# Five groups of modulation vectors moved from VectorE to TensorE matmuls in the pauses of the layer norms

### Which function is being tuned?

```python
def layer_norm(x, g, b):
    xf = x.astype(jnp.float32)
    mu = xf.mean(-1, keepdims=True)
    var = jnp.square(xf - mu).mean(-1, keepdims=True)
    return ((xf - mu) * lax.rsqrt(var + LN_EPS) * g + b).astype(x.dtype)

def modulate(x, shift, scale):
    return x * (1 + scale) + shift

def deepnorm_residual(x, y, g, b):
    return layer_norm(DEEPNORM_ALPHA * x + y, g, b)

def adaln_modulation(cond, w_ada, b_ada):       # w_ada: 1024 x 9216
    return jnp.split(jax.nn.silu(cond) @ w_ada + b_ada, N_MOD, axis=-1)

def ffn_sublayer(x, shift, scale, gate, w_gu, w_down, g, b):
    y = swiglu(modulate(x, shift, scale), w_gu, w_down)
    return deepnorm_residual(x, MACARON_WEIGHT * gate * y, g, b)
...
        x = ffn_sublayer(x, *mods_lat[0:3], ...)
        ctx = ffn_sublayer(ctx, *mods_ctx[0:3], ...)
        ...
        x = deepnorm_residual(x, mods_lat[5] * o_lat, ln_g[layer, 1], ln_b[layer, 1])
        x = ffn_sublayer(x, *mods_lat[6:9], ...)
```

### Which lines change?

Five groups of 512 modulation values, (layer 0, groups 15 and 16; layer 1, groups 7, 16 and 17), leave the lists of `ada_vec`. Each gets eight plain fp32 matmuls of TensorE (`fill`): the condition columns are the stationary operand, a 128x512 piece of the weights, untransposed, the moving one, and the sum is a row in a PSUM bank. The pieces are loaded (`fill_load`) into the buffers of the next stage's low parts before the down or output projection, and the eight matmuls stand in `Sums.finish`: two ahead of the first column sum, one behind it, one ahead of the inverse, four behind the second spread. The first write of the next stage's tiles (`self.after`) waits for the last of them. Behind the next stage's first matmuls ScalarE copies the row out of PSUM, four small matmuls turn it into columns, and VectorE adds the bias. The norm that ends the last feed-forward stage has no such group; there the steps in `Sums.finish` go on to the registered generator, now 2+1+1+4 steps instead of 0+0+2+1+4, and the last stage has no `early` list any more.

```diff
-            gens, later, trickle, fillers, lower = [], [], [], [], []
+            gens, later, trickle, filler, filled, fillers, lower = [], [], [], [], [], [], []
...
                     bs, sfree, si = banks.get()
                     us = new()
+                    yield from fill(2)
                     yield "colsum", us, bs, [(accS, self.s)], n, sfree
+                    yield from fill(1)
                     c = yield from columns(n, [(accQ, self.q)])
...
                     mean = yield from spread(n, col[:, 0:nb], [("ln_mean", u)])
-                    yield from fill(2)
+                    yield from fill(1)
                     yield "inverse", u, col[:, 8:8 + nb], col[:, 4:4 + nb]
-                    yield from fill(1)
                     r = yield from root_spread(n, c)
                     yield from fill(4)
                     return mean, r
...
+            def fill_load(l, g, free):
+                bank, bfree, bi = banks.get()
+                for k in range(KD):
+                    if not signals.at:
+                        side.append([("ada_w", (l,), 128 * k, 128, 512 * g, 512, 0)])
+                    yield "fill_load", l, g, k, pos["a"], free
+                    pos["a"] += 1
+                for k in range(KD):
+                    filler.append(("fill", l, g, k, bank, bfree))
+                filled[:] = [l, g, bank, bi]
...
             def fill(n):
                 for _ in range(n):
-                    if fillers:
+                    if filler:
+                        yield filler.pop(0)
+                    elif fillers:
                         yield from advance(fillers[0])
+
+            def fill_end():
+                if not filled:
+                    return
+                l, g, bank, bi = filled
+                filled.clear()
+                row, rfree, ri = tmps.get()
+                yield "fill_row", l, g, row, bank, rfree
+                banks.give(bi, ("ada_row", l, g))
+
+                def turned():
+                    b, free, bi2 = banks.get()
+                    yield "fill_turn", l, g, row, b, free
+                    tmps.give(ri, ("ada_t", l, g))
+                    yield "ada_mod", l, g, 2, b
+                    banks.give(bi2, ("mod", l, g))
+
+                later.append(turned)
...
-                    t = yield from dual(m[:, 0:n], XM[k][0][:, 0:n], XM[k][1][:, 0:n], self.read[k])
+                    t = yield from dual(m[:, 0:n], XM[k][0][:, 0:n], XM[k][1][:, 0:n], self.read[k] + self.after)
...
                 norm = Norm(n, keep, g, b, nxt)
+                norm.after = [("fill", *filled[0:2], KD - 1)] if filled else []
                 yield from norm.chain(sums)
+                assert not filler
+                later.append(fill_end)
                 return norm.xs, norm
...
-            def ffn(f, n, xs, ms, ln, nxt, early=(), late=(), free=()):
+            def ffn(f, n, xs, ms, ln, nxt, early=(), late=(), free=(), gap=None):
...
+                if gap:
+                    yield from fill_load(*gap, [("up", f, KF - 1)])
                 gate = yield from gate_cols(l, 2 + 6 * j, 0.5)
...
-                    fillers.append(keys_between(1, srcm, [("attn_out", KD - 1)]))
+                    fillers.append(keys_between(1, srcm, [("ada_t", 1, 17)]))
...
                         both = yield from side_by_side([("out", i) for i in range(3)], [out_tile(i) for i in range(3)], srcs, T, heads)
                         cols_.give(hi, ("hscale", 1))
+                        yield from fill_load(0, 16, fm)
...
                 yield "sqrt_table",
+                yield from fill_load(1, 17, [("attn_in", 7)])
...
-            xs, ms = yield from ffn(0, T, xs, ms, ("ln_g00", "ln_b00"), ("ln_g00", "ln_b00", 0, 3, 4), todo[0:8], todo[8:12], [("ada", 0, 3)])
+            xs, ms = yield from ffn(0, T, xs, ms, ("ln_g00", "ln_b00"), ("ln_g00", "ln_b00", 0, 3, 4), todo[0:8], todo[8:11], [("ada", 0, 3)], (0, 15))
             xs, ms = yield from even_mixer(xs, ms)
-            xs, ms = yield from ffn(1, T, xs, ms, ("ln_g02", "ln_b02"), ("ln_g02", "ln_b02", 1, 0, 1), todo[12:19], todo[19:21], [("so", 7)])
-            xs, ms = yield from ffn(2, T, xs, ms, ("ln_g10", "ln_b10"), ("ln_g10", "ln_b10", 1, 3, 4), todo[21:27], todo[27:30], [("down", 1, KD - 1)])
+            xs, ms = yield from ffn(1, T, xs, ms, ("ln_g02", "ln_b02"), ("ln_g02", "ln_b02", 1, 0, 1), todo[13:19], todo[19:21], [("so", 7)], (1, 7))
+            xs, ms = yield from ffn(2, T, xs, ms, ("ln_g10", "ln_b10"), ("ln_g10", "ln_b10", 1, 3, 4), todo[22:27], todo[27:30], [("down", 1, KD - 1)], (1, 16))
             xs, ms = yield from odd_mixer(xs, ms)
-            xs, tsum = yield from ffn(3, L, xs, ms, ("ln_g12", "ln_b12"), None, todo[30:32], (), [("attn_out", KD - 1)])
+            xs, tsum = yield from ffn(3, L, xs, ms, ("ln_g12", "ln_b12"), None)
...
+            def fill_load(l, g, k, j, free):
+                a = j % 2 * HC
+                w.all(free, done)
+                sp.dma_start(B((KD + k) * T, T), W[n_main + j // 2][:, a:a + HC]).then_inc(*sig("fill_in", l, g, k, n=16))
...
+            def fill(l, g, k, bank, free):
+                if k == 0:
+                    w.all(free, done)
+                    w.wait_ge(*done("fill_in", l, g, KD - 1))
+                a = 96 + 4 * k
+                pe.matmul(bank, c4[:, a:a + 128], B((KD + k) * T, T), start=k == 0, stop=k == KD - 1).then_inc(*sig("fill", l, g, k))
+
+            def fill_turn(l, g, row, bank, free):
+                w.wait_ge(*done("ada_row", l, g))
+                w.all(free, done)
+                for q in range(4):
+                    ins = pe.matmul(bank[:, 2 * q:2 * q + 2], row[0:2, q * 128:(q + 1) * 128], P("ident")[0:2, 0:2], start=True, stop=True)
+                ins.then_inc(*sig("ada_t", l, g))
...
+            def fill_row(l, g, row, bank, free):
+                w.wait_ge(*done("fill", l, g, KD - 1))
+                w.all(free, done)
+                act.activation(row[0:2, :], bank[0:2, :], ACTF.Copy).then_inc(*sig("ada_row", l, g))
```

More of the change, by code:

```diff
@@ L755, in ffn @@
                 if early:
-                    at_, rows = (2 * KD * T + (2 * KF - 4) * T, 2 * KD * T + (KF - 4) * T) if n == T else (19456, 27904)
-                    slots = Rot([B(at_ + m * T, T) for m in range(4)])
+                    slots = Rot([B(2 * KD * T + (KF + m) * T, T) for m in range(KF - 4, KF)])
                     for i in range(4):
                         slots.give(i, *free)
-                    crow = [[B(rows + (2 * s + h) * T, T) for h in range(2)] for s in range(2)]
+                    crow = [[B(2 * KD * T + (KF - 4 + 2 * s + h) * T, T) for h in range(2)] for s in range(2)]
                     gens.append(ada_vec(2 * f, early, slots, crow, free, None))
@@ L1831, in store @@
                 sp.dma_start(OUT[:, k, 0:L], Xt[k][:, 0:L]).then_inc(*sig("stored", k, n=16))
-            run({f.__name__: f for f in (start, load, ada_load, cond_load, load_memory, store)})
+            run({f.__name__: f for f in (start, load, ada_load, cond_load, fill_load, load_memory, store)})
             w.wait_ge(*done("stored", KD - 1))
@@ L2154, in tensor_program @@
             run({f.__name__: f for f in (
-                tables, linear, by_token, ada, ada_raw, ada_turn, colsum, spread, gate_columns, tail_columns, turn_kv,
+                tables, linear, by_token, ada, ada_raw, fill, fill_turn, ada_turn, colsum, spread, gate_columns, tail_columns, turn_kv,
                 gram, gate_rows, unit_turn, q_decay, level_p, level_u, u_values, w_keys, scan_v, scan_s, scan_own, head_turn,
@@ L2379, in scalar_program @@
             run({f.__name__: f for f in (
-                tables, start, cond_silu, split_hi, dual, evacuate, ada_row, square, root, deviation, sqrt_table, first_scale, glu, ln_mod, ln_out, ln_update,
+                tables, start, cond_silu, split_hi, dual, evacuate, ada_row, fill_row, square, root, deviation, sqrt_table, first_scale, glu, ln_mod, ln_out, ln_update,
                 gates_in, gates_exp, gates_ratio, short_conv, conv_silu, conv_glu, z_silu, tail_columns, turn_kv, decay, unit_turn, q_decay,
```

### What did one profiled run look like?

One profiled execution on the slowest core, in us unless ns is written; L12 is line 12 of the kernel. 1 busy time (PEld: TensorE's weight loads), 2 busy tenths in 40 slices (PEclk: granted clock), 3 DMA queues, 4 the chain that ended last, 5 costly groups with the idle time before them and its releaser, 6 DMA issues.

```text
span 2668.8 us, 42825 instructions
## 1 busy us (share of the span) xinstructions
PE 2517.6 (94%) x16288; PEld 2181.9 (82%) x16288; DVE 1764.2 (66%) x3491; ACT 1225.4 (46%) x2323; POOL 667.8 (25%) x604
## 2 busy tenths in 40 slices
PE   8999998997879999999999998999989999999998
PEld 5777887886767877887888877889989889899898
DVE  5886587898777677366764456677654567746666
ACT  5223324661254423324333325765545577555674
POOL 1101112003213111122111113021235533655335
PEclk9999998998989999999999998999989999999999
DMA  7554451220002455343553432246534444444434
GB/s 273 172 194 146 142 193 60 80 87 2 2 1 79 166 174 179 132 140 103 172 188 112 166 121 88 87 150 229 186 131 143 148 140 132 166 142 143 143 127 143
DMA packets 119324, 359.04 MB, mean 135 GB/s; under 512 B 13136, under 2 KB 15312, under 8 KB 118736
## 3 DMA queue, kind: packets, MB, share of 16 engines
q1 hardware_dynamic: 119120, 356.30, 39.4%
HBM read 355.20 MB, written 1.05 MB: 133 GB/s over the span
## 4 chain that ended last, share of the span: by engine, by line
PE 71%; DVE 11%; ACT 6%; issue 4%; DMA 4%; POOL 2%; SPq 0%; DVEq 0%; ACTq 0%; POOLq 0%
PE ps L1861 19%; PE ps L1864 19%; PE ps L1862 19%; DMA ring<-w_stream 4%; ACT spl L2178 2%; DVE work L2443 1%; DVE big L2443 1%; DVE spl L2419 1%; DVE big L2635 1%; PE ps L2090 1%; PE ps L1918 1%; PE ps L1912 1%; PE ps L1873 1%; PE ps L1875 1%; PE ps L1874 1%
## 5 line engine op out<-in xcount | busy, mean ns | idle before, releaser
L1861 PE MATMUL ps<-bigr,spl 128*128 128x256 f32 (+1 forms) x3880 | 1325.4, 342 | 50.3 <-DVE spl L2419 22.8
L1864 PE MATMUL ps<-bigr,spl 128*128 128x256 f32 (+1 forms) x3880 | 1306.4, 337 | 4.4 <-POOL bigr L2898 4.0
L1862 PE MATMUL ps<-bigr,spl 128*128 128x256 f32 (+1 forms) x3880 | 1303.6, 336 | 0.0
L2419 DVE TENSOR_TENSOR spl<-ring,spl 128x512 fp32r<-128x512 f32 x840 | 663.3, 796 | 593.4 <-ACT spl L2178 589.3
L2178 ACT ACTIVATE spl<-ring 128x512 fp32r<-128x512 f32 x1024 | 629.9, 627 | 780.0 <-PE ps L1864 525.8
L1861 PEld LDWEIGHTS ps<-bigr,spl 128*128 128x128 f32 x3880 | 742.4, 191 | 150.4 <-issue 29.0
L1864 PEld LDWEIGHTS ps<-bigr,spl 128*128 128x128 f32 x3880 | 742.1, 191 | 86.1 <-POOL bigr L2898 10.8
L1862 PEld LDWEIGHTS ps<-bigr,spl 128*128 128x128 f32 x3880 | 742.9, 191 | 74.5 <-issue 1.7
L2898 POOL TENSOR_TENSOR bigr<-work,bigr 128x512 fp32r<-128x512 f32 (+1 forms) x200 | 210.4, 1056 | 928.6 <-ACT bigr L2182 928.6
L2893 POOL TENSOR_TENSOR spl<-ring,spl 128x512 fp32r<-128x512 f32 x184 | 250.0, 1360 | 285.1 <-ACT spl L2178 284.5
L2182 ACT ACTIVATE bigr<-work 128x512 fp32r<-128x512 f32 (+2 forms) x240 | 123.3, 517 | 256.3 <-DVE work L2503 164.4
(11 more groups left out here) (301 smaller groups left out, 2381.7 us busy)
## 6 DMA issues: line engine op xcount, KB each, us to landing
ring<-w_stream SPq DMA_DIRECT2D x512, 512.0 KB, 3.4
big<-w_stream SPq DMA_DIRECT2D x280, 256.0 KB, 3.0
big<-w_stream SPq DMA_DIRECT2D x16, 512.0 KB, 10.8
X<-x_t SPq DMA_DIRECT2D x2, 1024.0 KB, 13.7
cst<-consts SPq DMA_DIRECT2D x1, 1537.5 KB, 9.9
X<-mem_t SPq DMA_DIRECT2D x1, 1024.0 KB, 5.7
out_t<-X SPq DMA_DIRECT2D x8, 128.0 KB, 2.1
prm<-params SPq DMA_DIRECT2D x1, 252.5 KB, 2.7
```

Source lines behind the costliest of these rows:

```text
L1861: pe.matmul(out, hi, x[0], start=k == 0, stop=False)
L1862: pe.matmul(out, lo, x[0], start=False, stop=False)
L1864: finish(pe.matmul(out, hi, x[1], start=False, stop=k == nk - 1), tile, key if k == nk - 1 else None)
L2419: dve.tensor_tensor(lo_half(h), raw_half(h), hi_half(h), SUB).then_inc(*sig("lo", h, by="lo_dve"))
```

### What were the times without the change?

| | before |
|---|---|
| time, median of 3 (lowest to highest) | 2672.0 us (2670.55 to 2672.45) |
| the profiled execution: own time, span | 2670.55 us, 2668.8 us |
| mean granted TensorE clock | 0.973 |
| TensorE matmul busy | 2517.6 us (94%) |
| VectorE busy | 1764.2 us (66%) |
| ScalarE busy | 1225.4 us (46%) |
| GpSimd busy | 667.8 us (25%) |
| moved by DMA | 359.04 MB, 135 GB/s |

### What did the forecast say?

TensorE, 94% busy, was taken to bound the kernel. Per pause 2.25 us gained less 1.5 us cost, 0.75 net, about 4 us for five, plus an estimated 3 us: -7 us, so 2665 us, range 2657 to 2673.

### Did it help?

Slower: a run takes 0.54% more time than it did.

The changed kernel took 2685.01 us (median of 4 runs, 2682.33 to 2690.29) against 2671.38 us for the kernel before in the same comparison: a ratio of 1.0054, 95% interval [1.004, 1.0067]. It is slower by about 14 us, 0.5%. The forecast was 2665 us, 7 us less than before.

What follows compares the result with a forecast made beforehand.

Steps and rivals of the forecast that it cites:

- the price of the four fills behind the second spread: In each pause, four fills take up to 2.4 us against a wait of 2.18 us, so 0.2 us is lost.
- The first four fills: Per pause: two free in the 1.79 us wait, two lengthening the chain about 0.4 us each; faster spreads return 0.75 us.
- The clock: Behind each pause, if the clock stays up, six products take 0.39 us instead of 0.63: 1.5 us gained.
- It added 3 us: Estimated extra gain because the first and the fourth pause have as low a clock for longer.
- The way that the forecast named as the strongest to the other side: Fills at half clock hold the first operand back 2.7 us per pause, about 13 us: 2681 us; slower overall got 0.18.
- Turning the row into columns: Four small matmuls per pause, costing 0.5 us at the column sums' 2.04 us for 16.
- The relief of VectorE: Next to nothing gained from 8 chunks less for each of five groups, as VectorE, busy 66%, seldom holds TensorE.

### Why was the prediction wrong?

The slowdown has two causes of about equal weight: the last four fill matmuls of each pause, and the loads of the weights that the fills read. The forecast put the first at 0.2 us per pause and didn't have the second. Taking either away brought the kernel, 1.0054 [1.004, 1.0067] of the kernel before, down to about 1.001: with only the first four of the eight fills 1.0011 [1.0001, 1.0022], with the loads spread over the first down products 1.0009 [0.9997, 1.0022].

The step that failed most is the price of the four fills behind the second spread. The forecast set 2.4 us of fills against a wait of 2.18 us ahead of the next stage and counted the difference, 0.2 us. Two things were wrong in it. First, a fill call costs 0.90 us and not 0.59 us: the forecast read a row of 32 matmuls of 0.59 us as 32 calls, but they were 16 calls of two matmuls each, as the eight calls of a pause showed, which are 16 matmuls. So the four last 3.60 us. The Trainium skill, page "FP8 and Floating Point Precision", section "TensorE Precision Notes", states that true fp32 takes four passes through the array; the trace agrees, with 0.90 us against 0.23 us between two products of the same 512 columns in the reduced format. Second, the last 0.73 us of the 2.18 us wait are ScalarE writing the high part of the next operand, up to the first product (1230.28 to 1231.01 us), and this write now stands behind the last fill; it is added to the fills and does not run beside them. (The fills' pieces lie in the buffers of the low parts only; the high part waits as well because the kernel has one wait for both parts. A kernel in which only the low part waits was not run.) 3.60 us against the remaining 1.45 us makes 2.15 us. The pause shown grew by 2.19 us, the wait of the first high part for the last fill. In the five pauses the last four fills cost 11 us (57.5 us with all eight fills, 46.4 us with the first four), where the forecast had 1 us.

The first four fills cost the pauses nearly nothing: 46.4 us with them, 45.9 us before. The forecast had that too, 0.8 us lost and 0.75 us won in each pause, but by luck in the sizes: in the pause shown the two fills on the chain cost 0.75 and 0.86 us, and both spreads became faster, not one, by 0.9 and 0.6 us.

The step that the forecast left out is the loads. At the start of three down stages eight fill loads, 2 MB, wait for the last up product, and SyncE issues in order. So the next piece of the weight stream, which had gone out 7.3 us ahead of the down products, went out 3.95 us behind their start (second such stage), and TensorE had to wait for weights. The first 32 weight tiles of these three stages took 5.8 to 8.9 us longer in all (three traces). With the loads issued two at a time behind the first four down products they took 65.28 us, as before the change. Whether the later issue or the 2 MB ahead weigh more was not taken apart.

The clock was judged rightly in its direction. It stayed at 1.00 in all five pauses (0.70 to 0.87 before), and the products behind them took 98.2 instead of 105.8 us, 7.6 us gained; the forecast had 7.5 us for these products. It added 3 us because the clock was low for longer in the first and the fourth pause. These did not come: the products behind those two gained 1.6 and 1.4 us, like the others. The way that the forecast named as the strongest to the other side, fills at half clock that hold the operand back by 2.7 us per pause, came to 2681 us. That lies near the measured time by luck: the operand was held back, by 2.2 us, but the fills ran at full clock, and the loads were not in it.

Turning the row into columns was put at 0.5 us per group. It is four more fp32 calls, eight matmuls, and with its gap took 1.2 us in each of the second and third gate and up stretches (in the third 217.60 us without it, 218.81 us with it), 0.75 us in the last one.

The relief of VectorE was put at next to nothing. With the five groups left out altogether the kernel took 2667.7 us, 0.998 [0.9968, 0.9992] of the kernel before: about 5 us, most of it in the second stage's gate and up products. VectorE's mean busy share of 66% hid a stretch where its low parts of the weights came late. Whether VectorE's freed time or the loads that went away did it is open.

Together, from matched starts in the traces: down starts +5.8 to +8.9, pauses +11.6, products behind them -7.6, gate and up -1.7 (turns +3.2, relief -4.9): +8 to +11 us. Measured were 14 us, and 11 us for a kernel that differs only in the last norm's steps. The 3 to 6 us between are not settled; the first mixer's scan and the first stage differ by as much from one execution to the next.

The two causes do not simply add up. With only the first four fills and the loads spread out as well, the kernel took 0.9995 [0.9982, 1.0009], hardly less than with the loads spread out alone. Without the last four fills TensorE idles for 2.17 us before the next stage, and the clock fell again behind most of these pauses. So the last four fills take 11 us from the chain, and they give 4 to 8 us back in the products behind it.

### What carries over to other kernels?

Filling a pause has a bill outside the pause: see where the fill's data is loaded, what those loads wait for, and what stands behind them in the queue at that moment. Count a matmul's calls against its rows in the profile before taking a row's duration as its price. A filler behind the last step of a chain may last only until the next operand can be written, if that write is made to wait for it; what is longer is paid in full, and what is left out may be paid in clock.

### What was not expected of the hardware?

One fp32 matmul of 128x512 appears as two matmuls, 0.43 us from start to start; the same product in the reduced format is one, 0.23 us after the last. In the two kernels without the last four fills, TensorE idled for 2.17 us at the end of each of the first four pauses, which were otherwise filled. Behind six of these eight the granted clock fell to half for some products (0.63 us each), behind the other two they ran at full clock. Behind 0.85 us of idleness, in the changed kernel, none fell. In the sparse scan of the first mixer the same work took 195.9 to 201.9 us, at a granted clock of 0.91 to 0.82 in its first 56 us.
